# A mixture-of-experts router with its weights held stationary, two tiles selected together, and the work around it reordered

## The chip, the cores and the metric

The kernel runs on one core of a Trainium2 chip. The metric is the device time of one execution in microseconds (us). Each of the times given is of a whole execution; the profile's span is the part of it between the first and the last recorded instruction.

## The reference

One step of a one-layer hybrid decoder for 256 prompt rows and 64 sample rows (8 sequences of 8 new tokens) that share weights, width 2048. After a mixer (RWKV-7 and sparse attention) come cross-attention, a hierarchical mixture of experts, and a final norm. What matters here:

```python
def post_mixer(...):
    x = x + jnp.concatenate([rw_out, at_out], axis=-1) @ w_out
    x = x + cross_attend(rmsnorm(x, g_cross), mk, mv, w_cq, w_co)
    return x + moe_ffn(rmsnorm(x, g_ffn), w_rg, b_rg, w_re, b_re, w1, w3, w2)

def hier_route(h, w_rg, b_rg, w_re, b_re):
    g_logits = h @ w_rg + b_rg                       # 4 groups
    grp = argmax(g_logits);  p_grp = softmax(g_logits)[grp]
    e_logits = (h @ w_re + b_re).reshape(N, 4, 8)[grp]   # 8 experts of that group
    vals, loc = top_k(e_logits, 2)
    return softmax(vals) * p_grp, grp * 8 + loc      # gates, expert numbers
```

Every row then goes through its two SwiGLU experts (2048 to 512 to 2048, 32 experts), weighted by the gates. All arithmetic is fp32.

## The kernel before, in words

Rows lie on partitions in three tiles: tiles 0 and 1 are the prompt (128 rows each), tile 2 the sample (64 rows; its 2048 columns are kept as two halves of 1024 on partitions 0 to 63 and 64 to 127). The program is a sequence of blocks, one for each stage; in a block every engine (TensorE, Vector, Scalar, GpSimd, SP with its DMA queue) has an order written out by hand and they meet through semaphores; all engines meet at a block's end. There is no planner. The last three stages concern us.

**cross** (from L2147). TensorE makes the prompt's attention logits, turns the cached keys of eight sequences (`turn_keys`, L2302, into two pairs of PSUM banks) which Scalar and Vector copy out (`take`, L2221 and L2426), makes the sample's logits and values, and multiplies by `w_co` in groups of four products with 512 columns (`x_out`, L2344); Vector adds each group to x (L2432). `x_out(n)` is column block n mod 4 of tile n div 4. Cross does `x_out(0)` to `x_out(5)`: all of tile 0, half of tile 1. Scalar's softmax exponents (L2227) and the copies share its queue. SP issues the sample's cached values (L2198), then cached keys 4 to 7, each behind a wait for turned keys (L2201), then the gain, the constants, the router's weights and biases, and, once the values are used, the first two expert units (L2682). At the end tile 0 is normalised (L2453), turned by TensorE into 16 feature blocks (`turn_rows`, L2125, through banks 5 and 6), kept by Vector with the gain (`keep_rows`, L2133), and multiplied with the router's weights (`router_logits`, L2139): the rows' 128-wide block is the stationary operand and the 36 weight columns (4 groups, 32 experts) are streamed, 16 products in one accumulation. An fp32 product is recorded as two passes, so as x32. Vector adds the bias (L2460).

**route** (from L2463). TensorE does the last two column blocks of tile 1 (L2536) and both of tile 2 (`x_sample`, L2542, on two column halves of the array); Vector adds them (L2597); Scalar squares them (L2510, L2518); then the norm of tile 1 (L2606 to L2610 on Vector, L2512 and L2514 on Scalar), its turn, keep and router, and the same for tile 2 (L2615 to L2629, L2520, L2522, L2559; two DMAs on Scalar's queue copy the small tile's scaled halves). `select(t)` (L2583 to L2588, then the helpers at L1567 and L1577 to L1583) is a chain of 14 Vector instructions, each waiting for the one before: the largest group, a mask on the other groups' experts, the two largest experts as a 0/1 mask `gt`. Six products with triangular and all-one matrices count the ranks of the rows in each expert (L2568 to L2573). Then Vector makes the slots and the number of rounds (L2640 to L2648) and the gates (L2650 to L2656), with two exponents on Scalar between (L2528, L2530).

**experts** (from L2686). Every engine loads the number of rounds into a register (L2721). Vector makes one-hot matrices from the slots (`onehots`, L2776), with which TensorE gathers the rows (L2894, L2897), and Vector keeps these (L2783); then come, for each pair of experts, the hidden products (L2914), the transpose (L2958), the second products (L2970) and the scatter (L2927, L2930) that Vector adds to x (L2790). Expert weights come as 12 units of 2 MB for a pair through a ring of six buffers; SP loads a unit when TensorE has released its buffer. After the last pair Vector takes 64 from the slots for a next round (L2820), and the final norm follows (L2832 to L2883, with GpSimd's product at L2844).

## Time and profile before

| | us |
|---|---|
| three runs | 2561.71, 2564.55, 2564.72 |
| their median | 2564.55 |
| the profiled execution, its own time | 2562.71 |
| its span | 2561.1 |
| TensorE busy over the span | 2388.7 (93%) |
| Vector, Scalar, GpSimd busy | 692.6, 437.1, 127.3 |
| DMA moved over the span | 615 MB, 240 GB/s |

The profile is of one execution of its own. Lines are those of the kernel before; PE is TensorE's products, PEld its loads of the stationary operand, DVE Vector, ACT Scalar, POOL GpSimd. PEclk is the clock that TensorE was granted as a share of 2.4 GHz: 1.00 is 2.4 GHz, 0.50 is 1.2 GHz. A busy TensorE is not a TensorE at its peak, and idle time of an engine off the chain costs nothing by itself.

### The profile page before, as it was taken

What the parts mean: (1) busy time and instruction counts of PE and PEld (TensorE: products, weight loads), DVE (VectorE), ACT (ScalarE), POOL (GpSimd) and SP (SyncE); (2) the same over time, 40 slices, a digit from 0 to 9 for tenths busy, and PEclk for the clock granted to TensorE, in tenths of its full rate; (3) what the DMA queues carried; (4) which work ended last, traced back from release to release, by engine and by line L of the source; (5) the groups of instructions that cost most, each with busy time, mean ns of one, the idle gap of its engine ahead of it and who ended that gap; (6) DMA issues with size and microseconds to landing.
All of it is one profiled execution on the core that took longest, in us unless ns stands there. A gap on an engine that the chain in (4) does not pass through costs nothing. (4 is left out here: it accounts for less than half of the span.)

```text
span 2561.1 us, 36161 instructions
## 1 busy us (share of the span) xinstructions
PE 2388.7 (93%) x14736; PEld 1306.9 (51%) x14736; DVE 692.6 (27%) x1295; ACT 437.1 (17%) x901; POOL 127.3 (5%) x181
## 2 busy tenths in 40 slices
PE   7999999999998898887999989999999999999997
PEld 4655675555555476766445654333333333333332
DVE  1052911111311274555311341111111111111113
ACT  1021012233332422221002320000000000000002
POOL 0000002200101002111000000000000000000000
PEclk9999999999999889999999979999999999999999
DMA  5622335576776121011434355999999999999997
GB/s 162 196 81 66 117 123 160 188 267 239 254 275 244 56 99 25 17 27 62 168 132 164 111 206 230 420 400 396 402 402 391 403 403 403 391 403 405 403 420 297
DMA packets 200795, 615.16 MB, mean 240 GB/s; under 512 B 39630, under 2 KB 115213, under 8 KB 149565
## 3 DMA queue, kind: packets, MB, share of 16 engines
q1 hardware_dynamic: 188141, 576.35, 58.6%
q0 software_dynamic: 10272, 35.96, 4.2%
q8 instruction: 122, 2.00, 0.3%
q10 hardware_dynamic: 2224, 0.56, 0.1%
q14 instruction: 36, 0.29, 0.0%
HBM read 600.56 MB, written 15.01 MB: 240 GB/s over the span
## 5 line engine op out<-in xcount | busy, mean ns | idle before, releaser
L364 PE MATMUL bank<-ht,w 128*128 128x320 f32 (+1 forms) x1888 | 565.3, 441 | 3.7 <-PEq L1616 2.6
L364 PEld LDWEIGHTS bank<-ht,w 128*128 128x128 f32 (+1 forms) x1888 | 340.9, 191 | 140.5 <-issue 29.7
L2970 PE MATMUL bank<-wexp,ut 128*64 128x512 f32 x1024 | 223.5, 594 | 11.0 <-ACT ut L2860 10.6
L2914 PE MATMUL bank<-work 128*64 128x512 f32 x1024 | 226.0, 594 | 1.5 <-DVE work L2783 1.5
L2914 PE MATMUL bank<-wexp,work 128*64 128x512 f32 x1024 | 225.0, 592 | 0.0
L2790 DVE TENSOR_TENSOR x<-x,bank 128x512 f32<-128x512 f32 x160 | 110.1, 688 | 371.9 <-PE bank L2927 363.8
L2970 PEld LDWEIGHTS bank<-wexp,ut 128*64 128x64 f32 x1024 | 71.9, 137 | 152.2 <-issue 136.6
L2914 PEld LDWEIGHTS bank<-wexp,work 128*64 128x64 f32 x1024 | 73.7, 137 | 146.0 <-issue 145.7
L2914 PEld LDWEIGHTS bank<-work 128*64 128x64 f32 x1024 | 72.3, 137 | 139.8 <-issue 138.8
L2894 PE MATMUL bank<-oh,fr 128*128 128x256 f32 x512 | 129.4, 396 | 7.4 <-DVE oh L2776 6.0
L1245 PE MATMUL bank<-work,fr 128*128 128x512 f32 x256 | 115.4, 609 | 1.0 <-DMA work<-in_w_out 0.7
L2894 PEld LDWEIGHTS bank<-oh,fr 128*128 128x128 f32 x512 | 93.1, 192 | 45.5 <-issue 27.3
L2927 PE MATMUL bank<-fr,sg 128*128 128x512 f32 x256 | 114.1, 599 | 0.0
L2860 ACT ACTIVATE ut<-bank 128x512 f32<-128x512 f32 x16 | 9.6, 597 | 498.3 <-PE bank L2958 498.3
L1122 PE MATMUL bank<-work 64*64 64x64 f32 (+1 forms) x944 | 82.5, 240 | 12.8 <-DVE work L984 7.5
L1895 ACT ACTIVATE work<-bank 128x512 f32<-128x512 f32 x128 | 75.8, 597 | 102.6 <-PE bank L1836 102.1
L1836 PEld LDWEIGHTS bank<-cm,work 128*128 128x128 f32 x512 | 62.1, 143 | 42.5 <-issue 14.6
L1123 PE MATMUL bank<-work 64*64 64x64 f32 (+1 forms) x944 | 82.7, 240 | 0.0
L1122 PEld LDWEIGHTS bank<-work 64*64 64x64 f32 x944 | 73.3, 134 | 16.5 <-issue 8.4
L1245 PEld LDWEIGHTS bank<-work,fr 128*128 128x128 f32 x256 | 49.2, 194 | 63.2 <-issue 63.0
L2927 PEld LDWEIGHTS bank<-fr,sg 128*128 128x128 f32 x256 | 47.3, 190 | 66.6 <-issue 65.7
L1836 PE MATMUL bank<-cm,work 128*128 128x128 f32 x512 | 79.9, 279 | 0.5 <-ACT work L1895 0.5
(478 smaller groups left out, 2385.1 us busy)
## 6 DMA issues: line engine op xcount, KB each, us to landing
wexp<-in_w_e SPq DMA_DIRECT2D x256, 1024.0 KB, 11.0
work<-in_w_e SPq DMA_DIRECT2D x128, 1024.0 KB, 13.5
w<-in_w_in SPq DMA_DIRECT2D x29, 2048.0 KB, 8.4
work<-in_cache_k SPq DMA_DIRECT2D x64, 512.0 KB, 5.6
x<-in_cache_v POOLq DMA_DIRECT2D x64, 512.0 KB, 5.7
work<-in_w_out SPq DMA_DIRECT2D x4, 2048.0 KB, 15.5
work<-in_w_out SPq DMA_DIRECT2D x2, 4096.0 KB, 13.3
work<-in_w_cq SPq DMA_DIRECT2D x1, 4096.0 KB, 13.7
```

The costliest lines, as they stand in the source:

```text
L364: ins = e.matmul(self.bank[self.bank_no[n]][:width, 0:TOK], self.w[:, c % 2, k, j:j + width], self.ht[:, k, :], start=(k == 0), stop=(k == ...
L1122: e.matmul(half(out, 0), half(lhs, 0), half(rhs, 0), start=True, stop=True)
L1123: return e.matmul(half(out, 1), half(lhs, 1), half(rhs, 1), start=True, stop=True)
L1245: return e.matmul(out[:, :], fr[:, k, t0:t0 + m], w, start=start, stop=stop)
L1836: ins = e.transpose(bank[g % 2][:, n * P:(n + 1) * P], kp[:, 4 * i + n, hp * P:(hp + 1) * P], cw("ident"))
L1895: a.activation(ktr[:, g % 8, :], bank[g % 2][:, :], ACT.Copy).then_inc(ktr_read, 1)
L2790: v.tensor_tensor(xs, xs, bank[SB[i % 4]][:, :], ALU.add).then_inc(sc_read, 1)
L2860: a.activation(ut, bank[0][:, :].rearrange("p (f s) -> p f s", f=4), ACT.Copy).then_inc(ut_read, 1)
L2894: e.matmul(bank[GB[j][i]][:, QS * y:QS * y + QS], hn[:, t, k * P:(k + 1) * P], oh[:, t, :], start=(t == 0), stop=False)
L2914: ins = e.matmul(half(bank[u // 4], a_), xg[buf][:, kk, P * h + SLOTS * a_:P * h + SLOTS * a_ + SLOTS], w[u % RING][:, a_, DE * k:DE * k + ...
L2927: ins = e.matmul(b[:, :], sg[:, t0:t0 + P], ys[:, CH * c:CH * c + CH], start=True, stop=True)
L2970: ins = e.matmul(half(bank[2 + c], a_), ut[:, f, SLOTS * a_:SLOTS * a_ + SLOTS], w[u % RING][:, a_, CH * c:CH * c + CH], start=(f == 0), s ...
```

## The change

- **Router.** The weights become the stationary operand and the rows are streamed: 16 products of a 36-column load, even blocks to PSUM partitions 0 to 35, odd blocks to 64 to 99, so that the array's two column halves alternate. Their two partial sums are copied to SBUF (Scalar for tiles 0 and 2, Vector for tile 1) and added by one more product with a matrix `both` that has two ones in each column.
- **Cross.** `x_out(6)` moves here from route, between the turn and the router's parts; the parts and their copy stay, the sum and the bias go to route. Key loads are issued ahead of the value loads; Scalar copies one key block ahead of the first exponents; Vector takes its key block ahead of the second maximum. Two small Vector instructions at the head set up the zeros and `both`.
- **Route.** TensorE: last block of tile 1, router sum of tile 0, `x_sample(0)`, turn of tile 1, `x_sample(1)`, parts of tile 1. Vector: `select(0)` runs between the keeps and the second sample add. Tiles 1 and 2 are selected in one chain of 18 instructions and a memset. Ranks that need only tile 0 are issued ahead, the others in four products after the last selection. The gates are made before the ranks are awaited.
- **Experts.** The first one-hots come before the count's load; those of a next round, and the subtraction from the slots, before the last pair's adds.

```diff
@@ helpers
-def router_logits(e, out, ht, wr, m):
-    for k in range(KT):
-        ins = e.matmul(out[:m, 0:NG + NE], ht[:, k, 0:m], wr[:, k, :], start=(k == 0), stop=(k == KT - 1))
+RL = NG + NE
+def router_parts(e, out, ht, wr, m):
+    for j in range(KT // 2):
+        for a_ in range(2):
+            ins = e.matmul(out[SS * a_:SS * a_ + RL, 0:m], wr[:, 2 * j + a_, :], ht[:, j // 2, 2 * (j % 2) + a_, 0:m], start=(j == 0), stop=(j == KT // 2 - 1))
     return ins
+def take_parts(a, lt, out, m, taken):
+    for r in (0, SS):
+        a.activation(lt[r:r + RL, 0:m], out[r:r + RL, 0:m], ACT.Copy).then_inc(taken, 1)
+def router_sums(e, out, lt, both, m):
+    return e.matmul(out[:m, 0:RL], lt[:, 0:m], both, start=True, stop=True)
@@ cross, SP
             sp.dma_start(x1[SS:P, 2, 0:D // 2], x1[0:SS, 2, D // 2:]).then_inc(s_half, 16)
-            for b in range(DB):
-                sp.dma_start(cvv[:, b, :, :], cvd[b]).then_inc(s_v, 16)
             for b in range(4, DB):
                 sp.wait_ge(kt_made, 2 * (b - 3))
                 sp.dma_start(ckk[:, b % 4, :, :], ckd[b]).then_inc(s_k[b % 4], 16)
+            for b in range(DB):
+                sp.dma_start(cvv[:, b, :, :], cvd[b]).then_inc(s_v, 16)
@@ cross, Scalar
             take(0, 1)
+            take(1, 0)
             exponent(0)
-            take(1, 0)
...
+            a.wait_ge(r_made, 1)
+            a.wait_ge(lt_zero, 2)
+            take_parts(a, lt[:, 0, :], bank[7], P, lt_read)
@@ cross, TensorE
             turn_rows(e, bank, (5, 6), hn, 0, ident, n_turned, n_kept, 0)
+            x_out(6)
             e.wait_ge(n_kept, 4)
             e.wait_ge(s_in, 80)
-            router_logits(e, bank[7], ht, wr, P).then_inc(r_made, 1)
+            router_parts(e, bank[7], ht, wr, P).then_inc(r_made, 1)
@@ cross, Vector
             v.memset(st[:, 10:11], EPS).then_inc(n_eps, 1)
+            v.memset(lt[:, :, :], 0.0).then_inc(lt_zero, 1)
+            v.tensor_tensor(S["both"][:, :], ident[:, 0:RL], ident[:, SS:SS + RL], ALU.add).then_inc(lt_zero, 1)
...
             logits(0)
-            logits(1)
+            scaled(1)
             take(1, 1)
+            largest(1)
...
-            v.wait_ge(r_made, 1)
-            v.wait_ge(s_in, 80)
-            v.tensor_tensor(lo[:, 0, :], bank[7][:, 0:NG + NE], br[:, :], ALU.add)
+            add(6)
@@ route, Scalar
+            a.wait_ge(lt_made, 2)
+            take_parts(a, lt[:, 0, :], bank[7], SS, lt_read)
             a.wait_ge(subs, 1)
@@ route, TensorE
-            x_prompt(2)
-            x_prompt(3)
+            for h in range(XH):
+                ins = e.matmul(bank[1][:, :], ots[:, h, 0:P], wco[:, h, CH * 3:CH * 4], start=(h == 0), stop=(h == XH - 1))
+            ins.then_inc(x_made, 1)
+            router_sums(e, bank[0], lt[:, 0, :], S["both"][:, :], P).then_inc(r_made, 1)
             x_sample(0)
-            x_sample(1)
             e.wait_ge(n_low, 1)
             e.wait_ge(n_high, 1)
             turn_rows(e, bank, (4, 5), hn, 1, ident, n_turned, n_kept, 0)
+            x_sample(1)
             e.wait_ge(n_kept, 4)
-            router_logits(e, bank[6], ht[1], wr, P).then_inc(r_made, 1)
+            router_parts(e, bank[6], ht[1], wr, P).then_inc(lt_made, 1)
+            e.wait_ge(lt_dve, 2)
+            e.wait_ge(x_added, 1)
+            router_sums(e, bank[1], lt[:, 1, :], S["both"][:, :], P).then_inc(r_made, 1)
...
-            router_logits(e, bank[7], ht[2], wr, SS).then_inc(r_made, 1)
+            router_parts(e, bank[7], ht[2], wr, SS).then_inc(lt_made, 1)
+            e.wait_ge(x_added, 2)
+            e.wait_ge(lt_read, 2)
+            router_sums(e, bank[2], lt[:, 0, :], S["both"][:, :], SS).then_inc(r_made, 1)
+            e.wait_ge(x_added, 3)
+            e.wait_ge(sel_done, 1)
+            upto = cmw(cmo, "upto")
+            e.matmul(bank[3][:, 0:NE], upto, gt[:, 0, :], start=True, stop=True)
+            e.matmul(bank[4][:, 0:NE], ones, gt[:, 0, :], start=True, stop=False)
+            e.matmul(bank[3][:, NE:NE * 3], ones, gt[:, 0, :].unsqueeze(1).to_broadcast([P, 2, NE]), start=True, stop=False)
             e.wait_ge(sel_done, 2)
...
+            e.matmul(bank[3][:, NE * 2:NE * 3], ones, gt[:, 1, :], start=False, stop=False)
+            e.matmul(bank[4][:, 0:NE], ones, gt[:, 1, :], start=False, stop=False)
+            e.matmul(bank[4][:, 0:NE], ones, gt[:, 2, :], start=False, stop=True)
+            e.matmul(bank[3][:, NE:NE * 3], upto, gt[:, 1:3, :], start=False, stop=True).then_inc(rk_made, 1)
@@ route, Vector
-            select(0)
-            add(0, 1, 2)
             add(1, 1, 3)
...
+            biased(0)
             add(2, 2, 0)
+            keep_rows(v, bank, (4, 5), ht[1], gx, n_turned, n_kept, 0)
+            select(0)
             add(3, 2, 1)
-            keep_rows(v, bank, (4, 5), ht[1], gx, n_turned, n_kept, 0)
...
+            v.wait_ge(lt_made, 1)
+            for r in (0, SS):
+                v.tensor_copy(lt[r:r + RL, 1, :], bank[6][r:r + RL, 0:P]).then_inc(lt_dve, 1)
             v.wait_ge(n_root, 2)
...
-            select(1)
-            v.wait_ge(r_made, 2)
-            d(v.tensor_tensor(lo[:SS, 2, :], bank[7][:SS, 0:NG + NE], br[:SS, :], ALU.add))
-            select(2)
+            biased(1)
+            biased(2)
+            select_last()
...
@@ experts, Vector
                     if begin:
-                        v.wait_ge(slot_ready, r + 1)
-                        onehots(r, q)
...
                     elif h == 1:
+                        v.tensor_scalar(slot[:, :, :], slot[:, :, :], -float(SLOTS), None, ALU.add).then_inc(slot_ready, 1)
+                        v.wait_ge(slot_ready, r + 1)
+                        onehots(r + 1, 0)
                         add(g, True)
-                        v.tensor_scalar(slot[:, :, :], slot[:, :, :], -float(SLOTS), None, ALU.add).then_inc(slot_ready, 1)
-            v.sem_inc(slot_ready, 1)
+            onehots(0, 0)
             v.memset(st_[:, 1, 0:1], EPS).then_inc(ms, 1)
             quads(v, number_of_rounds(v), step)
```

## Rows read from the trace of the kernel before

**Rows 1.** Windows: stretch, length, busy of five engines, PEclk, DMA share, GB/s

```profile
1484.50:1494.00 9.50, 8.96 (x30) 6.79 (x31) 3.15 (x19) 1.44 (x4) 0.00 (x0) 0.50 0.47 173
1494.50:1511.50 17.00, 15.85 (x74) 7.37 (x73) 7.78 (x17) 5.98 (x12) 0.00 (x0) 1.00 1.01 422
...
1540.00:2547.70 1007.70, 987.61 (x4323) 394.11 (x4321) 176.61 (x255) 68.95 (x117) 3.08 (x1) 1.00 0.95 389
```

**Rows 2.** TensorE's timeline in cross: start, length, line, operation, count, idle before

```profile
1437.58 1.06 PE L2302 MATMUL bank<-cm,ckk 128*128 128x128 f32 x8 [2.76 <-ACT fr L2221]
...
1444.59 1.09 PE L2302 MATMUL bank<-cm,ckk 128*128 128x128 f32 x8 [0.90 <-DMA ckk<-in_cache_mem_k]
...
1467.51 3.67 PE L2344 MATMUL bank<-work,x 128*128 128x512 f32 x8 [0.36 <-issue]
...
1481.41 1.25 PE L2125 MATMUL bank<-cm,fr 128*128 128x128 f32 x8 [0.42 <-DVE ht L2133]
1483.44 6.33 PE L2139 MATMUL bank<-wr,ht 128*128 128x36 f32 x32 [0.78 <-DVE ht L2133]
```

**Rows 3.** Scalar's and SP's timelines in cross

```profile
1433.43 5.61 SPq L2201 DMA_DIRECT2D ckk<-in_cache_mem_k  x4
...
1438.24 0.60 ACT L2221 ACTIVATE fr<-bank 128x512 f32<-128x512 f32 x1 [0.28 <-PE bank L2302]
...
1480.12 0.38 ACT L2280 ACTIVATE x<-bank 128x256 f32<-128x256 f32 x1 [4.71 <-PE bank L2384]
```

**Rows 4.** TensorE's timeline from route to the experts' first gather

```profile
1490.31 9.19 PE L2536 MATMUL bank<-work,x 128*128 128x512 f32 x16 [0.54 <-PEq L2193]
1499.42 7.09 PE L2542 MATMUL bank<-work,x 128*64 128x512 f32 x32
...
1515.45 3.40 PE L2559 MATMUL bank<-cm,fr 64*64 64x64 f32 x64
1519.65 2.06 PE L2139 MATMUL bank<-wr,work 128*64 128x36 f32 x32 [0.80 <-DVE work L2629]
...
1535.08 3.78 PE L2894 MATMUL bank<-oh,fr 128*128 128x256 f32 x8 [6.02 <-DVE oh L2776]
```

**Rows 5.** Vector's timeline in route and at the experts' head

```profile
1499.53 0.69 DVE L2597 TENSOR_TENSOR x<-x,bank 128x512 f32<-128x512 f32 x1 [2.75 <-PE bank L2536]
...
1508.60 1.29 DVE L2133 TENSOR_TENSOR work<-bank,gx 128x512 f32<-128x512 f32 x2 [0.15 <-PE bank L2125]
1509.80 0.15 DVE L2615 TENSOR_TENSOR stats<-stats 128x1 f32<-128x1 f32 x1
...
1519.51 0.15 DVE L2583 TENSOR_REDUCE gm<-rlog 128x1 f32<-128x4 f32 x1
...
1522.86 0.19 DVE L2633 TENSOR_TENSOR rlog<-bank,br 64x36 f32<-64x36 f32 x1
...
1526.33 0.17 DVE L2637 TENSOR_TENSOR xge<-rlog,gm 128x12 f32<-128x12 f32 x1
...
1529.10 0.26 DVE L2640 TENSOR_TENSOR slot<-bank,rgt 128x96 f32<-128x96 f32 x1 [2.43 <-PE bank L2573]
...
1532.05 0.26 DVE L2656 TENSOR_TENSOR gates<-rex,rws 128x96 f32<-128x96 f32 x1
...
1534.06 0.96 DVE L2776 TENSOR_TENSOR oh<-cmo,slot 128x768 f32<-128x768 f32 x1 [1.02 <-issue]
```

**Rows 6.** Scalar's timeline in route

```profile
1501.72 2.08 ACT L2514 ACTIVATE fr<-x,stats 128x1024 f32<-128x1024 f32 x1 [0.23 <-DVE stats L2608]
...
1511.07 2.02 ACT L2522 ACTIVATE fr<-x,stats 64x1024 f32<-64x1024 f32 x1 [0.23 <-DVE stats L2622]
...
1526.70 0.28 ACT L2530 ACTIVATE rex<-rex 128x96 f32<-128x96 f32 x1
```

**Rows 7.** Timelines of Vector and GpSimd in the tail

```profile
2547.85 1.38 DVE L2820 TENSOR_SCALAR slot<-slot 128x96 f32<-128x96 f32 x1 [0.16 <-DVE x L2790]
...
2544.62 4.53 POOL L2844 TENSOR_TENSOR x<-x,work 128x2048 f32<-128x2048 f32 x1 [1324.64 <-ACT fr L2875]
```

More of the change, by code:

```diff
@@ L2179, in cross @@
     n_eps, n_sq, n_sum, n_root, n_rstd, n_scaled, n_turned, n_kept, r_made = [
-        sem("n0_" + n) for n in ("eps", "squares", "sum", "root", "recip", "scaled", "turned", "kept", "logits")]
+        sem("n0_" + n) for n in ("eps", "squares", "sum", "root", "recip", "scaled", "turned", "kept", "parts")]
+    lt_read, lt_zero = sem("n0_parts_taken"), sem("n0_parts_zero")
     ident = cw("ident")
@@ L2533, in _ @@
         def _(e):
-            def x_prompt(c):
-                for h in range(XH):
-                    ins = e.matmul(bank[c - 2][:, :], ots[:, h, 0:P], wco[:, h, CH * c:CH * c + CH], start=(h == 0), stop=(h == XH - 1))
-                ins.then_inc(x_made, 1)
             def x_sample(c):
@@ L2592, in select, with select_last @@
                 v.sem_inc(sel_done, 1)
+            def select_last():
+                gl, el = lo[:, 1:3, 0:NG], lo[:, 1:3, NG:]
+                wide = lambda z, n: z.to_broadcast([P, 2, n])
+                g1 = gt[:, 1:3, :]
+                d(v.tensor_reduce(gm[:, 1:3], gl, AXX, ALU.max))
+                d(v.tensor_tensor(eg2[:, :, :], gl, wide(gm[:, 1:3].unsqueeze(2), NG), ALU.is_equal))
+                for j in range(2):
+                    d(v.tensor_tensor_scan(cg2[:, j, :], ones[:, 0:NG], eg2[:, j, :], 0.0, ALU.mult, ALU.add))
+                d(v.scalar_tensor_tensor(eg2[:, :, :], cg2[:, :, :], 1.0, eg2[:, :, :], ALU.is_le, ALU.mult))
+                d(v.tensor_scalar(eg2[:, :, :], eg2[:, :, :], -1.0, -NEG, ALU.add, ALU.mult))
+                d(v.tensor_tensor(el.rearrange("p t (g x) -> p t g x", g=NG), el.rearrange("p t (g x) -> p t g x", g=NG),
+                                  eg2[:, :, :].unsqueeze(3).to_broadcast([P, 2, NG, EPG]), ALU.add))
+                for t in (1, 2):
+                    d(v.max(m8[:, t, :], lo[:, t, NG:]))
+                d(v.tensor_tensor(g1, el, wide(m8[:, 1:3, 1:2], NE), ALU.is_gt))
+                d(v.tensor_tensor(eq2[:, :, :], el, wide(m8[:, 1:3, 1:2], NE), ALU.is_equal))
+                d(v.tensor_reduce(need2[:, :], g1, AXX, ALU.add))
+                d(v.tensor_scalar(need2[:, :], need2[:, :], -1.0, 2.0, ALU.mult, ALU.add))
+                for j in range(2):
+                    d(v.tensor_tensor_scan(cum2[:, j, :], ones[:, 0:NE], eq2[:, j, :], 0.0, ALU.mult, ALU.add))
+                d(v.tensor_tensor(cum2[:, :, :], cum2[:, :, :], wide(need2[:, :].unsqueeze(2), NE), ALU.is_le))
+                d(v.tensor_tensor(eq2[:, :, :], eq2[:, :, :], cum2[:, :, :], ALU.mult))
+                d(v.tensor_tensor(g1, g1, eq2[:, :, :], ALU.add))
+                v.memset(gt[SS:P, 2, :], 0.0).then_inc(sel_done, 1)
@@ L2594, in add, with biased @@
             def add(n, t, c):
-                v.wait_ge(x_made, n + 1)
+                v.wait_ge(x_made, n)
                 xs = x1[:, t, CH * c:CH * c + CH]
                 v.tensor_tensor(xs, xs, bank[n][:, :], ALU.add).then_inc(x_added, 1)
-            v.memset(gt[:, 2, :], 0.0)
-            v.memset(m8[:, 2, :], 0.0)
-            v.memset(gm[:, 2:3], 0.0)
+            def biased(t):
+                m = TILES[t][1]
+                v.wait_ge(r_made, t + 1)
+                d(v.tensor_tensor(lo[:m, t, :], bank[t][:m, 0:RL], br[:m, :], ALU.add))
@@ L2656, in _ @@
             d(v.tensor_tensor(gates[:, :, :], ex[:, :, :], b3(ws[:, :], NE), ALU.mult))
+            v.wait_ge(rk_made, 1)
+            d(v.tensor_tensor(slot[:, :, :], bank[3][:, 0:3 * NE].rearrange("p (t e) -> p t e", t=3), gt[:, :, :], ALU.mult))
+            d(v.tensor_scalar(slot[:, :, :], slot[:, :, :], -1.0, None, ALU.add))
+            d(v.tensor_copy(slot[SS:P, 2, :], slot[0:SS, 2, :]))
+            d(v.tensor_reduce(mc[:, :], bank[4][:, 0:NE], AXX, ALU.max))
+            nr = -(-TOK // SLOTS)
+            d(v.tensor_scalar(rf[:, 0:nr], cmw(cmo, "iota_slots")[:, 0:nr], float(SLOTS), mc[:, :], ALU.mult, ALU.is_lt))
+            d(v.tensor_reduce(rf[:, nr:nr + 1], rf[:, 0:nr], AXX, ALU.add))
+            d(v.tensor_copy(rounds[:, :], rf[:, nr:nr + 1]))
 UNITS = 12
```

66 lines of the change are left out of this document (27 added, 39 removed).

## The prediction

> **What bounds the kernel now.** I read the windows by stretch first, for who is busy and at which clock; then TensorE's timeline through cross-attention and routing, for its gaps; then the Vector and Scalar timelines, to see what each gap waited for; last the tail. From 1540 to 2547.7 us TensorE is busy 987.6 of 1007.7 us at clock 1.00 while the DMA moves 389 GB/s, though it moved 422 GB/s in an earlier stretch [rows 1]. So the experts run at TensorE's pace, nothing in them is edited but the order of a few Vector instructions, and what the change is worth is **by how much earlier the experts' first gather starts** (1535.08 now [rows 4]), plus what it does to the tail. In routing no engine is saturated: it is a chain that hops between TensorE, Vector and Scalar, so I follow that chain leg by leg. Two things stand out in it. The router's products (128-wide load, 36 columns streamed) run with the clock at 0.50, that is 1.2 GHz, and the dense group behind them still pays: x_prompt's two groups took 9.19 us against 3.67 for one at full clock [rows 1, 2, 4]. And after the last selection 8.75 us pass until the gather [rows 4, 5].
>
> **The legs, old against new.**
>
> *Cross-attention up to the router.* Two gaps: TensorE waits 2.76 us for a Scalar copy that stands behind the exponents, and 0.90 us for the cached keys, whose loads stand behind eight value loads in SP's queue [rows 2]. Putting the copy first shifts the first gap but does not remove it: the same exponents now come one copy (0.60 [rows 3]) later, and turn_weights behind them waits for the normalised rows. So about 0.55 is lost there, and 0.90 won when the keys are there: +0.35 (bounds -0.6, if the two new small Vector instructions at the stage's head delay the logits as well, and +0.9). On SP the value loads go behind four waits on turned keys, and behind them the gain, the router's weights, the biases and two expert units. Cost nothing: the key issues end at 1439.04 [rows 3] and would end earlier; from there the values (8 x 512 KB, 11 us at 389 GB/s) have until x_out(4) ends at 1471.2, the rest until after 1482.66 [rows 2]. Were they later, TensorE would stand at the sample's values.
>
> *Turned rows to the next stage.* Now 1482.66 to 1490.31, 7.65 us: wait 0.78, router 6.33, then 0.54 for the Vector add and the stage change [rows 2, 4]. New: one group of x_prompt, moved here from routing, 3.55 (3.67 less its drain), in which the keeps finish; the parts; two Scalar copies; the stage change, 0.4. The **parts** (36-wide loads on alternating column halves, 128 columns streamed) have no row. From below: x_sample is also halves, and 32 of its products with 512 columns took 7.09 [rows 4]; a quarter of that is 1.8. The small tile's old router, halves with 36 columns and 64-wide loads, took 2.06 [rows 4]. From above: low clock, twice as much, 4.0. I take 2.0, since the dense group right ahead has held the clock at 1.00 elsewhere [rows 1]. A copy of 36x128 lies between the 0.28 of a 96-column and the 0.38 of a 256-column activation [rows 3, 6]: two, 0.55. Sum 6.5: +1.15.
>
> *Stage start to the scaled tile 1.* Now 1490.31 to 1503.80 (Scalar's half, 1501.72 + 2.08), with two groups at mostly low clock ahead [rows 4, 6]. New: one group, 3.6, then add to scaled half as now (1499.53 to 1503.80, 4.27 [rows 5, 6]): 7.85 instead of 13.5, **+5.6**. The first router sum and x_sample(0) fit under the norm.
>
> *Tile 1 scaled to the small tile scaled.* Now to 1513.09, 9.3 us [rows 6], because both sample groups and the turn were already in hand. New: x_sample(1) stands behind the turn, and Vector runs keeps, 3.4 (from x_sample's end at 1506.5 to 1509.89), then select(0), 3.35 (14 instructions, as 1519.51 to 1522.86), and only then add(3): 0.69, square about 0.8, then 1509.80 to 1513.09 again, 3.3 [rows 4 to 6]. Vector's new wait for the parts of tile 1 comes with TensorE 0.8 us ahead, so it costs nothing at full clock (at low clock 1.2; behind it stand the reciprocal and the scaling, for which TensorE waits); its two copies hide under the root except 0.15. With 0.05 of hops 11.75: **-2.45**.
>
> *To the small tile's logits.* Now 1513.09 to 1522.86, 9.8 us, the middle of it tile 1's router, which ran until TensorE took up the turn at 1515.45, and select(1) [rows 4, 5]. New: turn and keep 4.2 (1515.45 to 1519.65), parts with 64 columns 1.8 (bounds 1.2, 3.6), copies 0.5, sum product 0.5 (two of twelve rank passes, 0.46 [rows 5]; bounds 0.3, and 0.7): 7.05. **+2.7**. Behind the Scalar copies' wait stand only the exponents and their table, needed a selection later. TensorE's new waits on copies and adds stand ahead of the small tile's turn, which waits for its scaling anyway, or ahead of a sum that needs them.
>
> *Selection.* Now 3.45 (1522.86 to 1526.33). New: both tiles at once, 18 chained instructions at 0.24 (3.35/14 [rows 5]), 0.3 for twice the columns, 0.25 for the add: 4.85, **-1.4**. Bounds 4.4 to 5.5.
>
> *Ranks, gates, slots.* Now 1526.33 to 1532.31: ranks 2.77 (twelve passes), then 14 Vector instructions, 3.2, one after the other [rows 5]. New: exponents end 0.65 in (1526.98 [rows 6]), seven instructions for the gates 1.6, under which eight rank passes, 1.85, finish; then seven for the slots, 1.6. About 3.95: **+2.0**. Should the ranks take the whole 2.77, 0.5 is lost.
>
> *To the gather.* Now 2.77 from the gates' end to the gather: stage change, the count's load, then one-hots 0.96, on which TensorE waits [rows 4, 5]. One-hots first: 0.6 + 1.0 = 1.6 if TensorE is ready; TensorE's own count load is no cheaper in any row, so at worst nothing is won. I take 1.85, near the first end, since Vector itself started 1.7 after the gates: +0.9.
>
> *Tail.* The slot subtraction took 1.38 us at 2547.85, beside GpSimd's product, which ran to 2549.15 [rows 7]; it moves, with another set of one-hots, under the last pair's products. The scaling that comes next is the larger and would run beside GpSimd too: between 0.2 (held to the same end) and 0.9; I take 0.2, by the row of the subtraction.
>
> **Sum:** 0.35 + 1.15 + 5.6 - 2.45 + 2.7 - 1.4 + 2.0 + 0.9 + 0.2 = 9.05. Against the profiled execution, 2562.71, that is 2553.7; against the median of the three runs, 2564.55, it is 2555.5. The profiled one lies inside the runs (2561.71 to 2564.72), so I give 2554.5.
>
> One rule speaks against the change. The rows: where 128x128 products hand over to 64-column ones at 1499.4, TensorE shows no idle time [rows 4]. The Trainium skill, TensorEngine Tiling (Array Packing), Key Properties, has it that changing the tiling mode drains the engine. It gives no price; the new order has some five more changes, and at 0.4 us each, an estimate from two of the rank products' twelve passes here (2.77/12 x 2 = 0.46), the sum would be 2 us less, inside the forecast's own ends below. The row decides: I count nothing.
>
> **Rivals.**
>
> *The clock stays low (10%).* If the products after the parts ran at 0.50, the two dense groups would cost 3.55 each more, x_sample(1) 3.6, turns and parts 1.5: 12 us against 9, some 2566. For it: the old router ran at the lower clock. Against: one and a half dense groups brought it back [rows 1, 4], and here a dense group stands on each side of the first parts.
>
> *The experts don't follow (4%).* If expert loads set the end, only the tail moves, 2562.5. Against: 422 against 389 GB/s [rows 1], and the loads after the ring are released by TensorE itself, so they move with it.
>
> *The halves do not run side by side (4%), slower.* Place: the parts, 32 passes in each of three tiles, counted at 0.06 us each. If every pass waited for the one before, as the rank passes do at 0.23 each (2.77/12 [rows 5]), a tile would take 7.4: 5.4 more for tile 0, 5.6 for tile 2, 4.6 for tile 1 behind its 0.8 of slack, and the end would be near 2570. It eats the gain from 0.16 us a pass (96 x 0.1). Against: 32 half-width passes with 36 columns took 2.06, 0.064 each, and x_sample's 0.22 is for four times the columns [rows 4].
>
> *Forecast, 82%:* its own ends are a gain of 4.5 (parts at low clock, gather and cross-attention at their bad ends) and 11.5 (good ends, tail 0.9), so 2551 to 2559; a tenth of this lies under 5.1 us. About 0.2%, 5.1 us, is what a measurement of this kernel can tell from no change. Faster 0.78, same 0.18 (low-clock rival, experts that don't follow, a short forecast), slower 0.04. The range, with a little of the low-clock case and of the spread of runs: 2550.5 to 2560.
>
> **What would show it.** Right: parts of tile 0 in about 2 us at clock 1.00; the key wait gone; routing's first add some 3.6 us after the stage's start; selection of two tiles under 5 us; gates, then slots, with no wait between; gather near 1526; the experts' 1007 us unchanged. Wrong: parts over 4 us, clock 0.50 in x_sample, a wait of the gather on TensorE's own count load, or a longer experts' stretch.

## The result and the profile after

| | before | after |
|---|---|---|
| first comparison, median of 5 runs each | 2561.71 (2557.31 to 2564.72) | 2546.35 (2545.16 to 2548.74) |
| its ratio, 95% interval | | 0.9947 (0.9935 to 0.9959) |
| repeat on one chip, 22 and 10 runs | 2560.45 (2554.21 to 2566.00) | 2551.71 (2546.85 to 2558.47) |
| its ratio, 95% interval | | 0.9965 (0.9953 to 0.9978) |
| profiled execution, span | 2562.71, 2561.1 | 2546.35, 2544.7 |

The change is faster, by 0.5% in the first comparison and 0.35% in the repeat. The forecast of 2554.5 (2550.5 to 2560) lay above the first comparison, whose five runs all end below its range; the repeat, 8.7 us by its medians, fits the 9.05 that the legs were summed to. Both are measurements of the same two kernels, and most of what follows is about why they differ.

The start of cross-attention, in the profile before and in the first one after:

```profile
1428.36 3.69 PE L2286 MATMUL bank<-mkt,qt 128*128 128x256 f32 x16 [0.78 <-PEq L2002]
```

```profile
1422.74 3.69 PE L2303 MATMUL bank<-mkt,qt 128*128 128x256 f32 x16 [0.78 <-PEq L2002]
```

TensorE in the first profile of the changed kernel, from cross-attention to the experts' first gather (start, length, line, operation, count, idle before):

```profile
1429.72 1.06 PE L2319 MATMUL bank<-cm,ckk 128*128 128x128 f32 x8 [0.52 <-DVE fr L2452]
1433.40 1.42 PE L2340 MATMUL bank<-cm,clg 128*128 128x128 f32 x8 [2.61 <-DVE clg L2448]
1434.75 3.23 PE L2328 MATMUL bank<-fr,qx 128*32 128x256 f32 x32
...
1476.70 1.25 PE L2125 MATMUL bank<-cm,fr 128*128 128x128 f32 x8 [0.42 <-DVE ht L2133]
1477.79 3.60 PE L2361 MATMUL bank<-work,x 128*128 128x512 f32 x8
1481.32 1.95 PE L2143 MATMUL bank<-ht,wr 128*36 128x128 f32 x32
1484.19 3.67 PE L2573 MATMUL bank<-work,x 128*128 128x512 f32 x8 [0.92 <-PEq L2207]
1487.70 0.31 PE L2153 MATMUL bank<-rboth,rpart 128*128 128x36 f32 x2
1487.93 3.65 PE L2569 MATMUL bank<-work,x 128*64 128x512 f32 x16
...
1504.13 2.08 PE L2592 MATMUL bank<-cm,fr 64*64 64x64 f32 x64 [1.91 <-ACT fr L2552]
1506.99 1.09 PE L2143 MATMUL bank<-work,wr 128*36 128x64 f32 x32 [0.78 <-DVE work L2693]
...
1519.47 3.60 PE L2957 MATMUL bank<-oh,fr 128*128 128x256 f32 x8 [3.80 <-DVE oh L2839]
```

Tile 0's router, 6.33 us before [rows 2], is parts of 1.95; the two dense groups that took 9.19 [rows 4] take 3.60 and 3.67. The key wait is gone, but a wait of 2.61 for the rows that Vector normalises from the first exponents stands ahead of turn_weights, and the sample's logits behind it take 3.23.

Vector in the same execution, the halves of tile 1 and of the small tile that Scalar scales, and GpSimd's product in the tail:

```profile
1509.12 0.19 DVE L2663 TENSOR_TENSOR rlog<-bank,br 64x36 f32<-64x36 f32 x1 [2.08 <-PE bank L2153]
...
1513.68 0.17 DVE L2700 TENSOR_TENSOR xge<-rlog,gm 128x12 f32<-128x12 f32 x1
...
1515.71 0.26 DVE L2709 TENSOR_TENSOR gates<-rex,rws 128x96 f32<-128x96 f32 x1
1516.00 0.26 DVE L2711 TENSOR_TENSOR slot<-bank,rgt 128x96 f32<-128x96 f32 x1
...
1518.13 0.96 DVE L2839 TENSOR_TENSOR oh<-cmo,slot 128x768 f32<-128x768 f32 x1 [0.55 <-PEq L2525]
...
2532.79 2.78 DVE L2901 SCALAR_TENSOR_TENSOR x<-x,stats,work 128x2048 f32<-128x2048 f32 x1
...
1490.16 2.07 ACT L2544 ACTIVATE fr<-x,stats 128x1024 f32<-128x1024 f32 x1 [0.23 <-DVE stats L2669]
...
1501.98 2.00 ACT L2552 ACTIVATE fr<-x,stats 64x1024 f32<-64x1024 f32 x1 [0.42 <-DVE stats L2688]
...
2528.88 4.54 POOL L2907 TENSOR_TENSOR x<-x,work 128x2048 f32<-128x2048 f32 x1 [1314.29 <-ACT fr L2938]
```

Selection is 1509.12 to 1513.68, and gates and slots follow without a wait, as foreseen. Leg by leg, with the prediction's own boundaries (a leg runs between the starts or ends of two such rows; the gain is the leg of the profile before less the leg here):

| leg, us | foreseen | first profile | repeat's profile |
|---|---|---|---|
| before cross-attention (no edit) | 0 | +5.62 | +3.12 |
| cross-attention, to the end of the turned rows | +0.35 | -0.91 | -0.99 |
| to the start of route | +1.15 | +1.41 | +1.42 |
| to tile 1 scaled | +5.6 | +5.45 | +5.45 |
| to the small tile scaled | -2.45 | -2.46 | -2.45 |
| to the small tile's logits | +2.7 | +4.63 | +2.08 |
| selection | -1.4 | -1.09 | -1.09 |
| gates, ranks, slots | +2.0 | +2.08 | +2.08 |
| to the gather | +0.9 | +0.88 | +0.97 |
| gather to TensorE's last product | 0 | +0.13 | -1.68 |
| tail | +0.2 | +0.66 | +0.69 |
| sum | 9.05 | 16.4 | 9.6 |

Eight of the legs agree between the two profiles to 0.1 us. Three do not: the unedited part ahead, the small tile's logits, and the experts. A theory has to say why these three.

### The profile page after: what moved, and what is told of

The parts are those of the page before. It is cut to its first block and busy times, and to the rows that moved or that the text cites. A ratio compares the mean times of both kernels' runs of the same rounds, so it can differ in the third digit from the quotient of the medians.

```text
span 2544.7 us, 36165 instructions
## 1 busy us (share of the span) xinstructions
PE 2374.8 (93%) x14738; PEld 1295.3 (51%) x14738; DVE 692.1 (27%) x1288; ACT 437.6 (17%) x905; POOL 127.2 (5%) x181
```

## The experiments

The theory: the edits are worth the 9 us of their legs; what the first comparison shows beyond that is where TensorE's clock stood at 0.50 in that execution, in edited and unedited stages. The main rival: the change shortens the earlier stages too, for instance by where its new buffers lie. A second pair concerns the clock in route: the dense group ahead holds it (the prediction), or the form of the router's products pulls it down.

**1. Both kernels once more.** No edit, for the first

> The kernel before once more, unedited. In the two profiles at hand cross-attention starts at 1428.36 us before and 1422.74 after, although nothing ahead of it was edited in the code. Theory A (chance: where TensorE's low-clock stretches fall differs from one execution to the next): with the same code the start of cross-attention moves by 2 us or more from 1428.4 here, and the distance from there to the gather stays at 106.7 within 1 us. Theory B (the change itself shortens the earlier stages, for instance by where its new buffers lie): the start is again at 1428.4 within 1 us.

and for the second

> The changed kernel once more, unedited. Theory A (chance): cross-attention starts 2 us or more away from 1422.7, or as late as in the kernel before. Theory B (systematic): again at 1422.7 within 1 us, 5 to 6 us ahead of the kernel before. On either, the distance from the start of cross-attention to the first gather is 96.7 within 1 us, 10 less than in the kernel before, since that is what the edits do.

Ratio of the kernel before to itself 0.9995 (0.9986 to 1.0004); of the change 0.9965, as above. Cross-attention started at 1429.73 and 1425.24, so the changed kernel's start moved by 2.5 us with nothing edited; the one before was late again, 1.37 from its first start, which neither theory of its text has. Its distance to the gather, 106.69, was as said. The second text's distance from there to the gather was missed: 99.25, not 96.7, all of it in one leg. In the repeat of the change TensorE shows:

```profile
1506.68 3.68 PE L2592 MATMUL bank<-cm,fr 64*64 64x64 f32 x64 [1.91 <-ACT fr L2552]
1511.14 1.93 PE L2143 MATMUL bank<-work,wr 128*36 128x64 f32 x32 [0.78 <-DVE work L2693]
1513.72 0.40 PE L2153 MATMUL bank<-rboth,rpart 128*64 128x36 f32 x2 [0.65 <-ACT rpart L2149]
```

The turn takes 3.68 where it took 2.08, the parts 1.93 where they took 1.09: the same instructions at half the clock (granted clock 0.53 from 1504 to 1522 us here). That is the 2.55 us between +4.63 and +2.08.

**2. The kernel before, four more executions**, to settle the rival, since both profiles of it had come late:

> The kernel before, unedited, second repeat. Chance: over the four repeats the start of cross-attention spreads as it does in the twelve kernels with the change (1421.1 to 1428.1), some of them below 1427. The change shortens the earlier stages: all four at 1428 or later.

> As the repeat before it: below 1427 in some of the four by chance, at 1428 or later in all if the change shortens the earlier stages. From the start of cross-attention to the gather 106.7 on either.

> As the two repeats before it: below 1427 in some of the four by chance, at 1428 or later in all if the change shortens the earlier stages.

> As the three repeats before it: below 1427 in some of the four by chance, at 1428 or later in all if the change shortens the earlier stages.

Cross-attention started at 1427.22, 1423.11, 1423.53 and 1425.05. Their times were 2562.45, 2558.16, 2557.53 and 2562.99; a fifth execution beside them, without a profile, took 2568.53. So both kernels spread alike: 1423.1 to 1429.7 in the six profiles of the one before (mean 1426.2), 1421.1 to 1428.1 in the twelve of kernels that have the change's earlier stages (mean 1425.4). It goes with the clock, though not wholly: in the windows from 880 to 1060 us PEclk was 0.91 in four of the eighteen profiles (start 1427.2 to 1429.7), 0.93 in six (1425.1 to 1428.1), 0.94 or 0.95 in eight (1421.1 to 1425.8). The first repeat and the third, both of the kernel before (stretch, length, busy of five engines, PEclk, DMA share, GB/s):

```profile
880.00:1060.00 180.00, 158.28 (x1945) 122.11 (x1944) 97.80 (x152) 49.77 (x92) 20.70 (x28) 0.91 0.18 50
```

```profile
880.00:1060.00 180.00, 157.60 (x2072) 122.94 (x2072) 100.32 (x161) 50.41 (x94) 20.68 (x28) 0.94 0.18 50
```

The same code got through 2072 passes in the 180 us instead of 1945. The rival falls as the cause of some 5 us; a shift of about 1 us would not show in this spread. The distance from cross-attention to the gather was not fixed either: 104.8 to 110.0 in the six, mean 106.67, where the text said 106.7. The two short ones (first and second of the four) had tile 0's router at full clock, 3.76 and 3.80 where the others have 6.3 to 6.4; in the long one (the fourth) the wait for the cached keys was 2.48, not 0.9, and the clock was low behind it (the next dense group 4.73, not 3.60):

```profile
1442.85 1.69 PE L2302 MATMUL bank<-cm,ckk 128*128 128x128 f32 x8 [2.48 <-DMA ckk<-in_cache_mem_k]
1444.34 4.73 PE L2344 MATMUL bank<-work,ot 128*128 128x512 f32 x8
```

**3. Cross-attention's orders undone.** First Scalar's and Vector's copies alone:

```diff
-            take(1, 0)
             exponent(0)
+            take(1, 0)
...
-            take(1, 1)
             largest(1)
+            take(1, 1)
```

> The changed kernel with Scalar's and Vector's key copies put back behind the first exponents and the second maximum; the key loads stay ahead of the value loads. Theory: the copy put first only moved the wait (turn_weights behind the exponents) and a low clock followed it; with the old order and the keys there in time TensorE runs from the start of cross-attention to the end of the turned rows in about 50.7 us (51.56 of the kernel before less its 0.90 for the keys), 1.8 less than the 52.48 of the change, and the whole is about 1.8 us faster than the change. Rival: the 2.76 us wait for the Scalar copy comes back and the stretch takes 52.5 to 53, no faster than the change.

then the loads on SP as well (the eight value loads ahead of the keys again):

> The changed kernel with all three orders in cross-attention undone: values loaded ahead of keys, Scalar's copy behind the first exponents, Vector's behind the second maximum. Theory: the stretch from the start of cross-attention to the end of the turned rows is that of the kernel before, 51.6 us within 0.5, with the 0.90 wait for the keys back; so 0.9 faster than the change if the reordering lost that much. Rival (the 0.92 lost is where the clock happened to fall): 52.5 again or above.

From the start of cross-attention to the start of the turned rows: 50.59 with the copies back, 51.72 with all three back, 52.48 in the change (51.56 before). The first, copies back and keys ahead:

```profile
1436.70 1.06 PE L2319 MATMUL bank<-cm,ckk 128*128 128x128 f32 x8 [2.76 <-ACT fr L2235]
1437.65 1.09 PE L2340 MATMUL bank<-cm,clg 128*128 128x128 f32 x8
1438.89 1.93 PE L2328 MATMUL bank<-fr,qx 128*32 128x256 f32 x32 [0.15 <-issue]
```

and the second, where the key wait is back:

```profile
1444.41 1.09 PE L2319 MATMUL bank<-cm,ckk 128*128 128x128 f32 x8 [1.06 <-DMA ckk<-in_cache_mem_k]
```

So the key loads win 1.13 (51.72 less 50.59) and the copies lose 1.89 (52.48 less 50.59). With the copies ahead turn_weights starts 0.49 later; then the clock is low (0.67 and 0.64 from 1433 to 1438 us in the first profile): the sample's logits take 3.23 instead of 1.93, turn_weights 1.42 instead of 1.09. The low clock there is no accident: the stretch takes 52.5 in all eight profiles with the copies ahead, and 50.6 to 51.7 in the four without and in five of the six of the kernel before. The sixth, with the long key wait of run 2, took 54.82; with the keys loaded first that wait did not show in any profile. The whole times, 2550.34 and 2552.85 with ratios 0.9955 (0.9937 to 0.9973) and 0.9962 (0.9947 to 0.9976), can't tell a microsecond from the change.

**4. The rows stationary again,** in the new order; the copies of the partial sums, the sum and their waits go:

```diff
-    for j in range(KT // 2):
-        for a_ in range(2):
-            ins = e.matmul(out[SS * a_:SS * a_ + RL, 0:m], wr[:, 2 * j + a_, :], ht[:, j // 2, 2 * (j % 2) + a_, 0:m], ...)
+    for k in range(KT):
+        ins = e.matmul(out[:m, 0:RL], ht[:, k // 4, k % 4, 0:m], wr[:, k, :], start=(k == 0), stop=(k == KT - 1))
```

> The changed kernel with the router's products in the old form: the rows stationary, the 36 weight columns streamed, no partial sums, no copies of them, no summing product; the new order of the work stays. Theory: the form of the products is worth under 1 us, the new order the rest. The clock stays at 1.00 in tile 0's product behind the dense group, which then takes 3.2 us (half of the 6.33 that it took at 0.50), against 1.95 for the parts and 0.57 for their copies: from the end of the turned rows to the start of route 9.7 instead of 8.97. Rival: it is the old form that pulls the clock down, dense group ahead or not: the product takes 6 us again, this stretch about 12.5, and x_prompt behind it more than 4.5 us instead of 3.67.

One execution, 2557.40:

```profile
1480.68 3.60 PE L2357 MATMUL bank<-work,x 128*128 128x512 f32 x8
1484.12 3.66 PE L2142 MATMUL bank<-wr,ht 128*128 128x36 f32 x32
1488.10 5.37 PE L2567 MATMUL bank<-work,x 128*128 128x512 f32 x8 [0.32 <-PEq L2206]
```

Behind a dense group the product runs at full clock, 3.66 (theory 3.2, rival 6), as it also did in two of the six profiles before with no dense group ahead. The stretch from the start of the turned rows (not their end, as the text has it) to route takes 10.00 (theory 9.7, rival 12.5). But the next dense group takes 5.37, as the rival has it: the clock fell behind the product. From the end of the turned rows to tile 1 scaled it costs 2.7 us (17.00 against 14.27), and from the start of cross-attention to the gather 102.37 against 99.25 of the repeat, both with the clock low at the small tile. In this order the form is worth some 3 us, not under 1; the order carries the rest.

**5. x_out(6) back in route,** so no dense group between the turn and the parts; its add goes with it, and the waits on the adds count one more:

```diff
             turn_rows(e, bank, (5, 6), hn, 0, ident, n_turned, n_kept, 0)
-            x_out(6)
...
             for h in range(XH):
+                ins = e.matmul(bank[5][:, :], ots[:, h, 0:P], wco[:, h, CH * 2:CH * 3], start=(h == 0), stop=(h == XH - 1))
+            ins.then_inc(x_made, 1)
+            for h in range(XH):
                 ins = e.matmul(bank[1][:, :], ots[:, h, 0:P], wco[:, h, CH * 3:CH * 4], ...)
```

> The changed kernel with x_out(6) back in route, as in the kernel before: no dense group between the turn of tile 0 and the parts. Theory: the group is worth little as cover (it hides the keeps, 1 us) and much for the clock: without it the clock falls to 0.50 in or right behind the parts, the two groups at the head of route take 9 us as in the kernel before, and from the end of the turned rows to tile 1 scaled takes 20 to 22 us against 17.15. Rival (only cover, the clock stays 1.00): 18.0 to 18.5.

One execution, 2549.59:

```profile
1478.53 1.94 PE L2143 MATMUL bank<-ht,wr 128*36 128x128 f32 x32 [0.79 <-DVE ht L2133]
1481.39 3.67 PE L2571 MATMUL bank<-work,x 128*128 128x512 f32 x8 [0.92 <-PEq L2207]
1484.90 3.60 PE L2574 MATMUL bank<-work,x 128*128 128x512 f32 x8
```

The rival was right: the clock stays at 1.00 with no dense group ahead, the groups take 3.67 and 3.60, and the move is worth the wait for the keeps that it covers, 0.79 (15.07 against 14.28 from the end of the turned rows). With run 4 that settles the second pair: it is the form of the products. In all six profiles of the kernel before PEclk is 0.80 to 0.93 from 1478 to 1504 us, in run 4 it is 0.93, and in the eleven with parts it is 1.00. Why the one form holds the clock and the other does not, no run shows.

**6. One column half instead of two**, one copy a tile:

```diff
-    for j in range(KT // 2):
-        for a_ in range(2):
-            ins = e.matmul(out[SS * a_:SS * a_ + RL, 0:m], wr[:, 2 * j + a_, :], ht[:, j // 2, 2 * (j % 2) + a_, 0:m], ...)
+    for k in range(KT):
+        ins = e.matmul(out[0:RL, 0:m], wr[:, k, :], ht[:, k // 4, k % 4, 0:m], start=(k == 0), stop=(k == KT - 1))
...
-    for r in (0, SS):
+    for r in (0,):
```

> The changed kernel with all 16 products of the router on one column half of the array, in one sum, so one copy per tile instead of two. Theory (the two halves run side by side): 32 passes of 128 streamed columns, one after the other, cost 0.11 each (8 passes of 512 columns take 3.60), so 3.6 us instead of 1.94 for tile 0, and from the turned rows to the start of route 10.3 instead of 8.97 with one copy saved. Rival (the alternation does nothing, the passes are bound by their loads): 1.94 again, and the stretch 8.7.

One execution, 2550.36:

```profile
1482.05 3.68 PE L2142 MATMUL bank<-ht,wr 128*36 128x128 f32 x32
```

3.68 instead of 1.94, and the stretch from the start of the turned rows to route 10.40 instead of 8.97. The halves do run side by side, 0.061 a pass against 0.115.

**7. Tiles 1 and 2 selected apart,** at the same place (the small tile's zeros are set early in route, and the last ranks wait for the third selection):

```diff
             biased(1)
+            select(1)
             biased(2)
-            select_last()
+            select(2)
```

> The changed kernel with tiles 1 and 2 selected one after the other, at the same place in the order, by the old chain of 14 instructions each. In the change Vector stands idle for 3 us between tile 1's bias and the small tile's. Theory: the selection of tile 1 runs in that idle time, and from the small tile's bias to the first difference takes 3.5 us instead of 4.56; where the clock is low in the small tile's turn (7.55 from scaled to bias) the end comes 0.7 earlier, where it is 1.00 (5.0) the bias itself is held up by 1 and nothing is won. Selecting together is then no gain of the change. Rival (the order as the change has it is what saves): 3.3 us more, since two chains follow each other.

One execution, 2551.56, Vector:

```profile
1512.11 0.18 DVE L2663 TENSOR_TENSOR rlog<-bank,br 128x36 f32<-128x36 f32 x1
...
1515.36 0.19 DVE L1583 TENSOR_TENSOR rgt<-rgt,req 128x32 f32<-128x32 f32 x1
1515.69 0.19 DVE L2663 TENSOR_TENSOR rlog<-bank,br 64x36 f32<-64x36 f32 x1
...
1519.16 0.17 DVE L2704 TENSOR_TENSOR xge<-rlog,gm 128x12 f32<-128x12 f32 x1
```

Tile 1's chain fits into the time in which Vector stood waiting (2.08 at 1509.12 in the first profile), and the last leg is 3.47 against 4.56. The turn ran at full clock here, and the small tile's bias came 6.45 after the scaling instead of 5.14: held up by 1.31, so nothing is won, as its text says for this clock, and 0.2 is lost in all. With the clock low, where the bias comes 7.69 after the scaling, the chain would be held up by little and win most of the 1.09; that was argued, not run. Either way selecting together is worth next to nothing against this order.

**8. The old order in the expert stage,** in short:

```diff
                     if begin:
+                        v.wait_ge(slot_ready, r + 1)
+                        onehots(r, q)
                         take_rows(r, q, buf, 0)
...
-                        v.tensor_scalar(slot[:, :, :], slot[:, :, :], -float(SLOTS), None, ALU.add).then_inc(slot_ready, 1)
-                        v.wait_ge(slot_ready, r + 1)
-                        onehots(r + 1, 0)
                         add(g, True)
+                        v.tensor_scalar(slot[:, :, :], slot[:, :, :], -float(SLOTS), None, ALU.add).then_inc(slot_ready, 1)
-            onehots(0, 0)
+            v.sem_inc(slot_ready, 1)
```

> The changed kernel with the old order in the expert stage: the first one-hots behind the load of the count, the subtraction from the slots behind the last adds. Theory: the leg from the last slot or gate to the first gather is 2.77 us again instead of 1.80 to 1.89, and from TensorE's last product to the end takes 14.1 instead of 13.47; the whole 1.6 longer. Rival (TensorE's own load of the count is what the gather waits for, and the tail's scaling is held by GpSimd's product anyway): both legs as in the change.

One execution, 2554.02:

```profile
1522.42 0.96 DVE L2839 TENSOR_TENSOR oh<-cmo,slot 128x768 f32<-128x768 f32 x1 [1.02 <-issue]
...
2539.27 1.38 DVE L2883 TENSOR_SCALAR slot<-slot 128x96 f32<-128x96 f32 x1 [0.16 <-DVE x L2853]
...
2540.81 2.35 DVE L2901 SCALAR_TENSOR_TENSOR x<-x,stats,work 128x2048 f32<-128x2048 f32 x1
```

The leg to the gather is 2.76 again, the tail 14.03 against 13.49: +0.9 and +0.5, as the theory had it.

**9. A better order, and extra products.** Three kernels: (a) run 3's copies, and tile 1's selection split, its first six instructions ahead of the small tile's keeps; (b) the change with extra products into a bank that nobody reads; (c) both. The core of (b):

```diff
             router_parts(e, bank[6], ht[1], wr, P).then_inc(lt_made, 1)
+            fill(CH)
...
             router_sums(e, bank[1], lt[:, 1, :], S["both"][:, :], P).then_inc(r_made, 1)
+            fill(CH)
+            fill(CH // 2)
```

with three more behind the first ranks and two behind the last, `fill(n)` being `e.matmul(bank[0][:, 0:n], ident, wco[:, 1, CH * 3:CH * 3 + n], ...)`. For (a), (b) and (c):

> The changed kernel with Scalar's and Vector's old key copies (key loads still first), and with tiles 1 and 2 selected apart, the first six instructions of tile 1's selection ahead of the small tile's keeps, where Vector waits for TensorE. Theory by the legs measured so far: start of cross-attention to the turned rows 50.6 instead of 52.5, from the small tile's bias to the first difference 3.47 instead of 4.56, the small tile's bias not later than in the change; 3.0 us less than the change, a ratio of about 0.9954 to the kernel before where the change gave 0.9965. Rival (the freed time is lost again to the clock in route): the legs as said, and the ratio no lower than that of the change.

> The changed kernel with extra products of 512 or 256 columns into a bank that nobody reads any more, put where TensorE waits in route: around tile 1's sum, behind the first ranks and behind the last. In the runs of the change the clock falls to 0.50 between 1505 and 1513 us and stays there until the gather. Theory (it falls because TensorE has little to do there): with the extra products it stays at 1.00 into the gather; small tile scaled to its bias takes 5.0 instead of up to 7.55, the first gather's eight passes 2.0 instead of 3.78; 2 to 4 us less than the change. Rival: the clock falls all the same, the extra products take 0.9 to 1.8 us each and hold up the turn and the ranks: 1 to 4 us more.

> The two last kernels together: old copies in cross-attention, tile 1's selection split, extra products in route. Theory: both gains add, 5 to 7 us less than the change, a ratio of about 0.994 to the kernel before, and legs of 50.6 (to the turned rows), 5.0 (small tile to its bias) and 3.47 (selection). Rival: as of the extra products alone, so no faster than the split alone.

(a): 2550.09, ratio 0.9953 (0.9936 to 0.9969), with two legs as said, 50.58 and 3.47; the small tile's bias came 6.61 after its scaling, with the turn at 3.63, between the change's 5.14 and 7.69. Its interval overlaps the change's, so its rival is not excluded. (b): 2553.52, ratio 0.9966 (0.9956 to 0.9976), no faster than the change, though the clock did hold. The repeat of the change and then (b), windows:

```profile
1478.00:1504.00 26.00, 22.47 (x146) 11.95 (x144) 13.01 (x36) 7.80 (x18) 0.00 (x0) 1.00 0.87 356
1504.00:1522.00 18.00, 9.86 (x114) 8.93 (x114) 9.35 (x39) 4.29 (x7) 0.00 (x0) 0.53 0.44 128
```

```profile
1504.00:1522.00 18.00, 12.05 (x136) 7.63 (x132) 10.77 (x47) 4.89 (x9) 0.00 (x0) 1.00 0.51 158
```

and TensorE in (b):

```profile
1505.97 1.54 PE L2578 MATMUL bank<-work,cm 128*128 128x512 f32 x4
1508.07 2.08 PE L2598 MATMUL bank<-cm,fr 64*64 64x64 f32 x64 [0.56 <-ACT fr L2552]
...
1523.33 3.65 PE L2968 MATMUL bank<-oh,fr 128*128 128x256 f32 x8 [3.23 <-DVE oh L2850]
```

The extra products kept 1.00 to the last ranks, in (b) and, for the small tile's leg (5.07), in (c); but the change has that by itself in some executions (5.14 in its first profile), and behind the 3.23 us in which TensorE then waits for the one-hots the clock falls, so the first gather takes 3.65 all the same (2.0 was expected). From cross-attention to the gather (b) takes 96.68, no better than the change at its good end (96.73; 99.25 in the repeat). (c): 2546.41 (2544.79 to 2549.55), ratio 0.9944 (0.9928 to 0.9960), legs 50.59, 5.07 and 3.47, and 93.59 from cross-attention to the gather. At the gather it is by these legs 1.64 us ahead of (a) (95.23) and 3 to 6 ahead of the change. Of the latter its profile gives 1.4 to 3.2 back in the unedited experts and tail (1028.45 from the gather to the end, against 1027.01 and 1025.23). Part of that may be a cost of the extra products: in (b) and (c), and in none of the other sixteen profiles, TensorE pauses a third time inside the experts, 1.85 and 1.42 us, waiting for nothing that the profile shows. Here it is in (b):

```profile
1922.35 3.65 PE L2988 MATMUL bank<-work 128*64 128x512 f32 x16 [1.85 <-issue]
```

The median of (c) lies 5.3 below the repeat's and beside the first comparison's; the intervals overlap, those of (a) and (c) too. Both (a) and (c) beat the kernel before; that (c) beats the change is likely by its legs and not shown by whole times.

## Why the prediction was right and wrong

- **What was right.** TensorE bounds the experts, and they follow the gather: their 1011.87 us are 1011.74 after (1011.05 to 1014.97 over the eighteen profiles). The legs to route, to tile 1 scaled, to the small tile scaled, ranks and gates, and to the gather came within 0.3 us each. The edited legs alone sum to 10.65 in the first profile and 8.16 in the repeat's, against 9.05: misses of both signs, so that the sum came as near as it did is in part luck. The rival of halves that do not run side by side is excluded by run 6, and the one of experts that do not follow by the legs. The one of a low clock is excluded where it stood, from 1478 to 1504 us; a stage later, at the small tile and the gather, the clock did fall. The hand-overs between shapes of products, for which nothing was counted, show no idle time here either: the group at 1487.93 starts as the sum at 1487.70 ends.
- **The step that failed: the base and the range.** The sum was set "Against the profiled execution, 2562.71" and the median of three runs, and the range took in, "with a little of the low-clock case", a little "of the spread of runs". The unedited stages were counted at nothing, and by the code rightly so; but the same code reaches cross-attention anywhere from 1421.1 to 1429.7. The profiled execution of before was one of the late ones, the first profile after, whose time is the median itself (2546.35), one of the early ones: 5.62 us that no edit made. Of the 16.4 us between these two profiles 9.05 were foreseen; the 7.35 beyond are this 5.62, 1.93 of the small tile's logits, and -0.2 of all other legs together. A median of three runs (2564.55) was 4 us above that of 22 (2560.45). Against the latter the sum of 9.05 gives 2551.4, and the repeat measured 2551.71. That all five runs of the first comparison came out low is not explained by this scatter alone: only two of the repeat's ten lie below the highest of the five (2548.74). Whether the chip or the hour has a part in it was not tested.
- **Mis-sized: the small tile's logits,** +2.7 against +4.63 and +2.08. I had put a turn of 3.40, which was mostly at low clock [rows 4], into the sum as if it were a constant; it is 2.08 to 3.68, by the clock. The terms given there add up to 7.0, not 7.05, and those of the ranks to 3.85, not 3.95, which changes nothing here.
- **Mis-sized: cross-attention,** +0.35 against -0.91. The keys are worth 1.13 (0.90 foreseen). The copy put first costs 1.89 (0.55 foreseen): the wait that moved was seen, and at 0.49 rightly sized, but not the low clock behind it. The leg lies outside my bounds (-0.6 to +0.9).
- **Wrong reason, right number (luck): "the dense group right ahead has held the clock".** The parts keep the clock without it (run 5), and the old form loses it with it (run 4). The number, 2.0 for the parts, stood at 1.95.
- **The tail,** 0.66 against 0.2: the scaling was not held to the same end, and so ended 0.43 earlier behind TensorE's last product (4.36 against 4.79); the other 0.23 lie behind it, in instructions that no edit touches. It starts at 2532.79, while GpSimd's product runs (2528.88 to 2533.42), and takes 2.78 where it takes 2.35 behind that product (run 8): 0.43 lost while the two overlap by 0.63. The Trainium skill, SBUF — State Buffer, SBUF: two separate sides, says that Vector (with two SBUF inputs against a GpSimd instruction that reads SBUF, or in a mode that uses two ports) and GpSimd lock each other out, the later one until the first ends. By that, an estimate from these rows, the scaling would end at 2533.42 + 2.35 = 2535.77; it ended at 2535.57, so the trace is near it, and spans of GpSimd are rough.
- **Selection,** -1.09 against -1.4, was right in size. That it was needed at all was not asked: run 7.

What stays open: why the clock falls behind the moved copy in all eight profiles that have it ahead, why the five runs of the first comparison were all low, and why (c) is not clearly apart from the change in whole times. An undisturbed price of the remaining low clock at the gather was not measured.

## What to carry to other kernels

Compare stages, not spans: a leg between two rows repeats to 0.1 us where the clock stands, while whole times of this kernel scatter by 12 us on one chip, so a forecast of 9 us needs a base from many runs and a range that holds that scatter. Price a TensorE row together with the clock granted in it, and carry both prices. Before merging two chains of small instructions, look for idle time into which one of them fits.

## What the runs showed of the hardware that was not expected

- The same instructions in unedited stages take up to 8.6 us more or less (1421.1 to 1429.7 us to cross-attention). Where the granted clock from 880 to 1060 us is 0.91 they start late (1427.2 and more), where it is 0.94 or 0.95 early (1425.8 and less); at 0.93 both occur.
- Sixteen fp32 products with a 128-wide load and 36 streamed columns bring the clock down in or behind them, 7 of 7 times (0.80 to 0.93 from 1478 to 1504 us); with a 36-wide load and 128 columns streamed it stayed at 1.00 there, 11 of 11. Sixteen of the latter on alternating halves took 1.94 us, on one half 3.68.
- Inside the experts TensorE pauses twice for about 2 us, waiting for nothing that the profile shows, in all eighteen profiles (1.6 to 2.5; 2.24 and 2.07 in the first profile after). In the repeat the clock fell behind the second pause (0.90 and 0.87 from 2165 to 2180 us), and the stretch from gather to last product is 1013.55 there against 1011.74. The pauses in the first profile:

```profile
1912.79 0.61 PE L2967 MATMUL bank<-cm,og 128*128 128x128 f32 x3 [2.24 <-issue]
...
2165.21 0.61 PE L2967 MATMUL bank<-cm,og 128*128 128x128 f32 x3 [2.07 <-issue]
```
